# Two-block hybrid network on one core: a wait before the first query product moved one step down, a weights' product in two parts, and one gate's move swapped with a weight rounding

**Profile.** One profiled execution on the slowest core, in us unless ns is written; L12 is line 12 of the kernel. 1 busy time (PEld: TensorE's weight loads), 2 busy tenths in 40 slices (PEclk: granted clock), 3 DMA queues, 4 the chain that ended last, 5 costly groups with the idle time before them and its releaser, 6 DMA issues.

```text
span 2461.4 us, 31870 instructions
## 1 busy us (share of the span) xinstructions
PE 2429.6 (99%) x12368; PEld 1987.1 (81%) x12368; DVE 1116.8 (45%) x2116; ACT 1030.3 (42%) x1544; POOL 1252.9 (51%) x1662
## 2 busy tenths in 40 slices
PE   8999999999999999999999999999999999999998
PEld 6877778888778787888888888878977788888887
DVE  7965765222795576422332113199266423211102
ACT  5344576323524467532443323243366533322321
POOL 5543554555553455455555554584443455555553
PEclk9999999999999999999999999999999999999999
DMA  4232122222222212222322222332221122222222
GB/s 157 90 107 79 61 76 71 95 95 102 88 93 74 86 52 86 70 102 94 112 95 95 96 101 86 130 119 70 94 70 69 69 103 94 94 95 94 99 98 86
DMA packets 64689, 224.30 MB, mean 91 GB/s; under 512 B 7399, under 2 KB 10983, under 8 KB 64412
## 3 DMA queue, kind: packets, MB, share of 16 engines
q1 hardware_dynamic: 62908, 216.49, 25.5%
q0 software_dynamic: 1632, 5.78, 0.8%
HBM read 219.57 MB, written 3.99 MB: 91 GB/s over the span
## 4 chain that ended last, share of the span: by engine, by line
PE 89%; DVE 6%; ACT 3%; POOL 1%; issue 1%; DMA 1%; SPq 0%; DVEq 0%; ACTq 0%
PE proj L186 78%; PE att L186 1%; PE proj L871 1%; PE att L850 1%; PE att L965 1%; PE att L951 1%; PE att L2146 1%; PE att L895 1%; PE att L906 1%; DVE h_low L537 1%; DVE hT L543 1%; POOL weight_low L163 1%; PE att L861 1%; DVE dq L1393 1%; ACT b_logits L2508 1%
## 5 line engine op out<-in xcount | busy, mean ns | idle before, releaser
L163 POOL TENSOR_TENSOR weight_low<-ring,weight_high 128x256 fp32r<-128x256 f32 x1584 | 1224.6, 805 | 1149.0 <-ACT weight_high L133 1126.0
L186 PE MATMUL proj<-h_high,weight_high 128*128 128x512 f32 x2000 | 787.5, 394 | 3.8 <-DVE h_low L537 1.5
L186 PE MATMUL proj<-h_high,weight_low 128*128 128x512 f32 x2000 | 778.8, 389 | 0.0
L186 PE MATMUL proj<-h_low,weight_high 128*128 128x512 f32 x2000 | 778.7, 389 | 0.0
L133 ACT ACTIVATE weight_high<-ring 128x1024 fp32r<-128x1024 f32 x391 | 411.9, 1054 | 400.8 <-PE proj L186 378.1
L186 PEld LDWEIGHTS proj<-h_high,weight_high 128*128 128x128 f32 x2000 | 375.5, 188 | 98.5 <-ACT sq_ L1006 5.3
L186 PEld LDWEIGHTS proj<-h_low,weight_high 128*128 128x128 f32 x2000 | 375.5, 188 | 79.0
L186 PEld LDWEIGHTS proj<-h_high,weight_low 128*128 128x128 f32 x2000 | 375.7, 188 | 75.1
L2744 DVE TENSOR_TENSOR b_big<-proj,b_big 128x512 f32<-128x512 f32 x42 | 29.0, 691 | 376.3 <-PE proj L186 376.3
L186 PE MATMUL proj<-b_act_high,weight_high 128*128 128x512 f32 (+1 forms) x352 | 134.9, 383 | 0.0
L186 PE MATMUL proj<-b_act_high,weight_low 128*128 128x512 f32 (+1 forms) x352 | 134.6, 382 | 0.0
(11 more groups left out here) (504 smaller groups left out, 3540.8 us busy)
## 6 DMA issues: line engine op xcount, KB each, us to landing
ring<-in_stream SPq DMA_DIRECT2D x396, 512.0 KB, 3.2
xT<-in_x SPq DMA_DIRECT2D x4, 512.0 KB, 6.8
idx<-gate_rows POOLq DMA_DIRECT2D x8, 256.0 KB, 4.0
out<-hT SPq DMA_DIRECT2D x8, 256.0 KB, 2.2
bias_rows<-bias_row SPq DMA_DIRECT2D x2, 512.0 KB
b_logits<-in_mem POOLq DMA_DIRECT2D x1, 1024.0 KB, 6.2
bias_rows<-bias_row SPq DMA_DIRECT2D x1, 768.0 KB
consts<-in_const SPq DMA_DIRECT2D x1, 576.0 KB, 10.0
```

The costliest lines, as they stand in the source:

```text
L163: self.s_low.on(pool.tensor_tensor(self.low[:, c % self.slots, cols], self.raw[:, c % self.slots, cols], self.high[:, c % HIGH, cols], ALU ...
L186: mm = pe.matmul(out, a, b, start=(k == 0 and i == 0), stop=(k == n - 1 and i == 2))
```

**Starting point.**

| what | value |
|---|---|
| time, median of 3 | 2463.27 us |
| the profiled execution's own time | 2463.75 us |
| its span | 2461.4 us |
| TensorE busy (matmuls) | 2429.6 us, 99% |
| VectorE, ScalarE, GpSimd busy | 45%, 42%, 51% |
| granted TensorE clock, mean | 0.998 |
| chain that ended last | PE 89%, DVE 6%, ACT 3%, POOL 1%, issue 1%, DMA 1% |

**Computes.**

```python
proj = rmsnorm(x, mix_norm) @ w_in
u_ssm, q, k, v, xq, g_ssm, g_attn, g_mem = split(proj)
y_ssm  = gelu(s5_scan(u_ssm, ...))                      # state-space branch
glu_a, glu_b = split(y_ssm @ ssm_w_glu)
br_ssm = glu_a * sigmoid(glu_b)
# dilated attention: 3 patterns, mixed by their softmax denominators
lse = logsumexp(logits);  out = softmax(logits) @ v
mix = softmax(lse, over the 3 patterns)
br_attn = sum(mix * out) @ attn_w_up
br_mem  = cross_attention(xq, rmsnorm(mem) @ w_kv) @ xattn_w_up
x = x + (sigmoid(g_ssm)*br_ssm + sigmoid(g_attn)*br_attn + sigmoid(g_mem)*br_mem) @ w_out
```

**Patch.** Three edits, all in the mixing layer of the second block. (1) TensorE waited for the move of `u3` ahead of the first filler product `q0`; it now waits ahead of the second (`m == 1`), where the first step that reads `u3` stands. (2) The product of the three patterns' mixing weights with the reciprocal of their sum was one VectorE instruction of 128x1536; it is now one of 128x512 for pattern 0, and, after pattern 0's values have been taken from their bank, one of 128x1024 for the two others. This runs once in each pair. (3) For the last gate, `glb7`, ScalarE empties the bank first; the rounding of the next weight chunk, which `move` puts ahead, is left to the line after it (`W.round(act, "gla7")`).

```diff
         steps = {IN: ssm_in, LAGS: lambda _: ssm_lags(), WITHIN: ssm_within, OUT: ssm_out}
-        G.moved(pe, "u3")
         for m, (n, i) in enumerate(FILLERS):
+            if m == min(SSM_STEPS):
+                G.moved(pe, "u3")
             for step, half in SSM_STEPS.get(m, []):
                 steps[step](half)
...
             if i == 0 and d >= 1:
                 act.wait_ge(s_glu.sem, d)
-            move(f"{('g0', 'glb')[i]}{d}", ssm_gates[:, i, :])
+            if (i, d) == (1, KD - 1):
+                bank = G.whole(act, f"glb{d}")
+                G.empty(act.activation(ssm_gates[:, 1, :], bank[:, :], ACT.Copy), f"glb{d}")
+            else:
+                move(f"{('g0', 'glb')[i]}{d}", ssm_gates[:, i, :])
             if i:
                 W.round(act, f"gla{d}")
...
             link(dve.reciprocal(top, top))
-            link(dve.tensor_tensor(x, x, wide, ALU.mult))
+            link(dve.tensor_tensor(x[:, 0, :], x[:, 0, :], top, ALU.mult))
+
+        def dil_other_weights(p):
+
+            link(dve.tensor_tensor(mixing[p][:, 1:3, :], mixing[p][:, 1:3, :],
+                                   mixing[p][:, 3, :].unsqueeze(1).to_broadcast([P, 2, T]), ALU.mult))
...
             G.empty(dve.tensor_tensor(by_class(out, g), as_class(bank[:, :], g), by_class(x[:, g, :], g), ALU.mult), name)
             settle(dve, s_v)
+            if g == 0:
+                dil_other_weights(p)
             if g:
```

**After the run.** New time over old: 0.9985, so close to no change.

The kernel with all three edits takes 2459.06 us (2457.29 to 2462.19, 19 runs) where the one before takes 2462.91 us (19 runs at the same time): a ratio of 0.9985, with a 95% interval of 0.9979 to 0.9991. That is 3.7 us less (2.2 to 5.2), inside 0.2% and clear of no difference. The forecast was 2460.5 us.

A forecast was written before the change was run, and what follows sets the result against it. The prediction took TensorE, 99% busy, to bound the kernel. Idle time of 0.69 us (u3 wait), 1.26 us (mixing weights, two pairs) and 0.71 us (last gate) summed to 2.66 us saved, for 2460.5 us, range 2457.0 to 2463.2 us.

The forecast's parts named there:

- The step that TensorE bounds the kernel: Whole kernel: TensorE is 99% busy, so an edit returns only TensorE's idle time at its place, not another engine's shortening.
- The step that the first query product reads nothing of `u3`: First query product: it needs nothing from the move of u3, so TensorE's 0.69 us of idle there goes.
- The fear that ScalarE's and VectorE's chain between the first scores and the mixing might hold a part: Between first scores and mixing: the two engines' own chain may hold part of the first 0.69 us.
- The step that pattern 0's weights alone release the bank 1.5 us earlier: Mixing weights, both pairs: a first part of about 0.76 us ends the 0.63 us idle, saving 1.26 us for two pairs.
- the weights of the two other patterns did not end when they ended before: Mixing weights: the forecast had the two other patterns' weights end when they ended before, ahead of their first use.
- The step that at the last gate 0.71 us go: Last gate: the swap releases the next product about 0.95 us earlier, removing 0.71 us idle; the rounding slips 0.5 us.
- The sum of 2.66 us: All three places: 0.69 + 1.26 + 0.71 us, all on the path that sets the end, nothing added to TensorE.
- The strongest way to the other side: Stops move to the next wait and the extra VectorE instruction delays copies, some 1 us over both pairs: 2464.5 us.

**Why the prediction was right in direction and mechanism, and low in size.**

**The main cause.** The change gives back four stops of TensorE, and each is worth 0.94 to 0.98 us, read from the profiles between the same two instructions: 0.98 at the first query product, 0.94 and 0.98 at the mixing weights of the two pairs, 0.97 at the last gate. That is 3.87 us in the traces, of which 3.7 us are left at TensorE's last products, beside 3.7 us (2.2 to 5.2) in the times. Kernels with one of the three edits alone had the same stretches shorter by 0.98 us (the wait moved), 0.93 and 0.98 us (the weights split), and 0.95 us (the last gate), so the gains are shown to be separate and to add up.

**The step that TensorE bounds the kernel, so that each edit gives back only the time in which TensorE stands still.** Right. TensorE's own work is unchanged, and the times moved by what its stops cost. Later in the traces 0.2 us of the 3.87 is given back, half of it by one slow first matmul near 1970 us; 3.7 us reach TensorE's last products.

**The step that the first query product reads nothing of `u3`, so that 0.69 us go.** Right in mechanism; the term measured 0.98 us. The fear that ScalarE's and VectorE's chain between the first scores and the mixing might hold a part was unfounded: with this edit alone that chain began 0.96 us sooner.

**The step that pattern 0's weights alone release the bank 1.5 us earlier, more than the 0.63 us of idle, so that 1.26 us go in two pairs.** The conclusion held, one estimate in it did not. The first part was put at 0.76 us, a third of the old instruction's 2.29; it took 1.22. The old 2.29 was no plain work of three thirds: another VectorE instruction of the same shape, the subtraction of the maximum, took 1.76 us. The missing 0.53 us sit at the start of the multiplication: 0.66 us of a GpSimd piece (the weights' low part, 1826.04 to 1826.78) were still to run when it started at 1826.12. The split doesn't move that start against GpSimd's piece, so the 0.53 us stay with whatever part comes first. So the release came about 1.07 us earlier (2.29 less 1.22), not 1.5, and cleared the need by 0.3 us (1.07 less 0.78, the delay of TensorE's start) and not by the wide margin that the forecast saw. The run with two patterns' weights first shows how near that was: its first part took 1.76 us, the release came 0.53 us earlier only, and each pair kept a stop of 0.40 us. One more statement did not hold: the weights of the two other patterns did not end when they ended before, but 0.89 us later, counted from the log-sum products (18.41 against 17.52 us). That cost nothing, as their first use began 3.3 us after their end (1826.17 to 1829.50).

**The step that at the last gate 0.71 us go, while the rounding slips by 0.5 us for a chunk that isn't next.** Right in mechanism; the term measured 0.97 us. The release came 0.96 us earlier, counted from the start of the transposes ahead of it, close to the 0.95 that the forecast worked out (1.70 to 0.74 us). It looked like a margin of 0.24 us over the idle row's 0.71, but TensorE's start had been delayed by 0.96 us, so nothing was to spare: the product starts 0.05 us after the move's end in both kernels (1911.13 to 1911.18, 1905.13 to 1905.18). That the stop went whole is luck; a move 0.1 us longer would have left one. The rounding started 0.47 us later, as forecast.

**The sum of 2.66 us.** This is the step that was mis-sized, by 1.2 us: the four stops gave 3.87 us. It took the idle brackets for the price of a stop. Idle is counted from the modelled end of the last matmul (start plus 0.39 us), but in an unbroken run the next one starts 0.23 us after the last, before that end. In the first pair the last matmul of before started at 1828.17 and the next at 1829.18: 1.01 us, of which 0.23 would have passed anyway, so 0.78 was lost and not 0.63. The first matmul after the stop is also followed after 0.34 us in place of 0.23, and the next few have a little more each. Together that is the 0.94 us. At the last gate the slow first matmul is not saved (its row says 0.50 us in both kernels); there the whole difference lies ahead of the start: 1.75 us from the first start of the transposes to the product in the kernel before (1909.43 to 1911.18), 0.79 in the changed one (1904.39 to 1905.18). Why the first matmul behind a stop is slow stays open. A tiny idle bracket doesn't mean a cheap stop: with two patterns' weights first, 0.07 us of idle stood for 0.40 us.

The page "TensorE: Matmul & The Clock Gate" of the Trainium skill says the same of the unbroken run, under "Step-by-step: what each phase is for": the drain of a matmul overlaps the fill of the next. The trace agrees, with a duration of 0.39 us and a pitch of 0.23.

**The strongest way to the other side,** that the stops only move to the next wait and the extra VectorE instruction pushes the copies past their readers, did not occur. The weights of the two other patterns ended 1.95 us after pattern 0's values began (1824.22 to 1826.17), and the copy behind them started at 1826.21, well ahead of the product at 1828.06.

**What to carry to other kernels.**

Price a stop of TensorE by the distance of two starts less the pitch of the unbroken run, and add the slow restart; the idle bracket alone is too low, here by 0.26 to 0.35 us at each stop, which matters when stops are short and many. When an instruction is cut so that its first part releases someone, price the first part by an instruction of its own size, plus what another engine's overlapping work adds at its start, and not by its share of the whole. And where a change is worth 1 us in 2460, compare stretches between the same two instructions: for each single edit the interval of the timed ratio still reached 1, while its stretches agreed with those of the full change to 0.02 us.

**What the runs showed of the hardware.**

A VectorE operation with two inputs in SBUF waits when it starts while GpSimd is in a subtraction on SBUF. The rows of the kernel before, from the timeline of the first pair:

```profile
1811.75 3.28 POOL L163 TENSOR_TENSOR weight_low<-ring,weight_high 128x256 fp32r<-128x256 f32 x4
```

```profile
1813.16 1.27 DVE L2979 TENSOR_TENSOR b_big<-b_big 128x512 f32<-128x512 f32 x1 [4.27 <-ACT b_big L2531]
1814.47 1.11 DVE L2980 TENSOR_TENSOR b_big<-b_big 128x512 f32<-128x512 f32 x1
...
1815.61 1.76 DVE L2981 TENSOR_TENSOR b_big<-b_big 128x1536 f32<-128x1536 f32 x1
...
1818.93 0.69 DVE L2983 TENSOR_TENSOR b_big<-b_big 128x512 f32<-128x512 f32 x1 [1.56 <-ACT b_big L2538]
```

GpSimd is busy until 1815.03. The two 128x512 operations that start before that take 1.27 and 1.11 us; the same shape takes 0.69 once GpSimd rests, and 128x1536 takes 1.76. The multiplication of the weights starts while GpSimd's last piece of four runs (1826.04 to 1826.78 in the kernel before) and takes 2.29, 0.53 more than its equal. The added time is about the same for every size of the first part: 1.22 for 128x512 (0.53 over 0.69), 1.76 for 128x1024 (0.54 over the 1.22 that the other part of this size took), 2.29 for 128x1536. So it is a wait at the start, and not a slower rate.

The length of the wait is set by what is left of GpSimd's piece when VectorE starts. Two more places of the kernel before, GpSimd's piece and the VectorE operation that starts during it:

```profile
1965.72 0.74 POOL L163 TENSOR_TENSOR weight_low<-ring,weight_high 128x256 fp32r<-128x256 f32 x1
1966.21 0.80 DVE L3093 TENSOR_TENSOR b_big<-b_big,b_logits 128x512 f32<-128x512 f32 x1
...
1975.48 0.74 POOL L163 TENSOR_TENSOR weight_low<-ring,weight_high 128x256 fp32r<-128x256 f32 x1
1975.73 1.04 DVE L3093 TENSOR_TENSOR b_big<-b_big,b_logits 128x512 f32<-128x512 f32 x1
```

With 0.25 us of the piece left the operation takes 0.11 us more than 0.69, with 0.49 left 0.35 more, and with 0.66 left the weights' multiplication takes 0.53 more: each time what is left, less about 0.14 us. Over the whole trace of the kernel before, 126 operations of 128x512 with both inputs in SBUF start with 0.15 to 0.75 us of a piece left, and 124 of them fit this to 0.02 us (the other two took longer); the 159 that start while GpSimd rests take at most 0.69 us. With an input in PSUM there is no wait: all 133 of those that start during a piece take at most 0.70 us. The 0.53 us was the same in every run here only because the multiplication started 0.06 to 0.07 us into a piece in each.

It goes the other way too: in the changed kernel GpSimd's next piece starts 0.05 us after the second part of the weights (128x1024) and takes 1.78 us instead of 0.74, while that part takes its plain 1.22.

The page "SBUF — State Buffer" of the Trainium skill, under "Who interferes with whom", says that a VectorE instruction with two SBUF inputs contends with a GpSimd instruction that reads SBUF, and that the order of issue decides which of the two is blocked. The trace agrees, with the waits above. No run here moved GpSimd's work away, but the fit of the wait to what is left of the piece leaves little room for another cause.
